# Recurrence products spread over all four quarters of the array, low-rank products alternated, and the first half of each post-norm taken early

## The diff under test

1. In the recurrence, odd pairs f keep the token-side tiles (matrices between tokens, z, u, y, the values turned to tokens) with the heads' halves exchanged: head 2f+e lies on half (e+f) mod 2. Feature-side tiles (keys, state, rates) stay. `cross` makes products with source and destination halves of their own, even f into one bank and odd f into the next, 192 columns each, so that two results share a pair of banks. The banks of z, y, u, the state and the turned y are laid out anew, with other waits; y's products with the values and the state stand beside z's ahead of z's copy, and the chunks' z ends after them.
2. The low-rank products of the two 64-row inputs alternate.
3. In `full_gemm` the last pieces of token tile 1 (4 of them for the output projections, 3 for the FFN ones) do all their first column halves and then all their second; `post` of that tile squares and multiplies the first half when it is there.
4. The order of the end of y (`finish`) against other VectorE work changes, and a small table moves to another address.

```diff
@@ -526,8 +528,9 @@
                     "aak", "ark", "arb", "v", "b", "k"]
         DVE_STEPS = ["Dt", "Et", "D", "R2", "R3", "J", "W", "T", "Aak", "Ark", "Arb"]
         ACT_STEPS = ["P2", "P4", "P8", "R", "F", "F2", "V", "B", "K"]
-        POST_BANK = (2, 3)
-        Z_BANK, U_BANK, Y_BANK, S_BANK, YT_BANK = 0, 1, (6, 7), 4, 5
+        POST, STATE, YT = ((1, 0), (1, 1)), (2, 0), (2, 1)
+        ZY = ((0, 3), (3, 0))
+        FH = FT // 2
...
+            return psum[:, 2 * q:2 * q + 2, FH * CH * i:FH * CH * (i + 1)].rearrange("p b (g n) -> p b g n", n=CH)
+
+        def by_pair(t):
+            return t.rearrange("p (g b) n -> p b g n", b=2)
...
+        def y_at(c):
+            return ZY[0][c % 2], 1
+
+        def u_bank(c):
+            return 2 * ZY[1][c % 2]
+
         def spread(t):
             return t.unsqueeze(1).to_broadcast([P, FT, CH])
+
+        def spread2(t):
+            return t.unsqueeze(1).unsqueeze(1).to_broadcast([P, 2, FH, CH])
 
 
...
+                    for k in range(2):
+                        kk = 2 * pairs[j] + k
+                        c = slice(512 * nh, 512 * nh + 512)
+                        ins = three(psum[:, acc_bank(m, t) + nh, :], ah[:, kk, t * P:(t + 1) * P],
+                                    al[:, kk, t * P:(t + 1) * P], kt_of(w_hi, i0 + j, k)[:, c],
+                                    kt_of(w_lo, i0 + j, k)[:, c], start=j + k == 0,
+                                    stop=j == last and k == 1)
+                    return ins
+
+                tail = [j for j, t in order if t and (last, 1) in order][-TAIL[m % 2]:]
                 for j, t in order:
+                    if t and j in tail:
+                        continue
...
                         pe.wait_ge(lo_done, split_no(i0 + j) + 1)
                         if j < n_ready:
                             pe.wait_ge(ready, base + j + 1)
                     for nh in range(2):
-                        if (j, t) == (last, 1) and nh and m < 3:
-                            norm_tile(m, 0)
-                        for k in range(2):
...
+                if tail:
+                    ins.then_inc(p_half, 1)
+                for j in tail:
+                    if j == last and m < 3:
+                        norm_tile(m, 0)
+                    half_piece(j, 1, 1).then_inc(used, 1)
 
             def feature_strip(i, bank, between=None):
 
...
@@ -1133,11 +1172,9 @@
             pe.wait_ge(shifted, 1)
             pe.wait_ge(l_act, 1)
             for j in range(FT // 2):
-                lora_pair(j, j, slice(0, LORA), wg[0:LORA, 0, :], z_mm)
-            for j in range(FT // 2):
                 if j == 1:
                     pe.wait_ge(fm_out, 2)
-                lora_pair(j, (3, 6, 7)[j], slice(LORA, P), wg[LORA:P, 0, :], a_mm)
+                lora_pairs(j, (j, (3, 6, 7)[j]))
             strip(3)
             pe.wait_ge(l_act, 2)
             pe.wait_ge(z_ev, 3)
...
+            FEAT, TOK = (lambda f, e: rows_of(e)), (lambda f, e: rows_of(e + f))
+
+            def each(bank, lhs, rhs):
 
                 for f in range(FT):
                     for e in range(2):
-                        r = rows_of(e)
-                        ins = pe.matmul(psum[r, bank, CH * f:CH * f + CH], lhs(r, f), rhs(r, f),
-                                        start=True if start is None else start and f == 0,
-                                        stop=True if stop is None else stop and f == FT - 1)
+                        r = TOK(f, e)
+                        ins = pe.matmul(psum[r, bank, CH * f:CH * f + CH], lhs(r, f), rhs(r, f), start=True, stop=True)
+                return ins
+
+            def cross(at, lhs, rhs, src, dst, start=None, stop=None, more=False):
+
+                q, i = at
+                for f in range(FT):
+                    for e in range(2):
+                        r = src(f, e)
+                        c = CH * (FH * i + f // 2)
+                        ins = pe.matmul(psum[dst(f, e), 2 * q + f % 2, c:c + CH], lhs(r, f), rhs(r, f),
+                                        start=True if start is None else start and f < 2,
+                                        stop=True if stop is None else stop and f >= FT - 2, skip_group_check=more)
                 return ins
 
             def V(c, n):
...
 
-            def mm(c, i, lhs, rhs, bank=None):
-                each(2 * c + i if bank is None else bank, lhs, rhs).then_inc(pm[c], 1)
+            def mm(c, i, lhs, rhs):
+                each(2 * c + i, lhs, rhs).then_inc(pm[c], 1)
+
+            def post_pair(c, a, b):
+                cross(POST[0], *a, FEAT, TOK)
+                cross(POST[1], *b, FEAT, TOK).then_inc(pm[c], 2)
 
             def at1(c, i):
                 return lambda r, f: x1[r, c, i, f, :]
...
-                each(2 * c + 1, ar(c, 0), rows64(aT, c)).then_inc(pm[c], 1)
+                cross((c, 0), rows64(aT, c), ar(c, 0), FEAT, TOK)
+                cross((c, 1), ar(c, 0), rows64(aT, c), FEAT, TOK).then_inc(pm[c], 1)
             for c in range(NCH):
                 V(c, "D")
                 each(2 * c, at1(c, 1), at1(c, 0))
...
                     A(c - 1, "K")
-                mm(c, 0, rows64(k_T, c), ar(c, 0), POST_BANK[0])
-                mm(c, 0, rows64(k_T, c), ar(c, 1), POST_BANK[1])
+                post_pair(c, (rows64(k_T, c), ar(c, 0)), (rows64(k_T, c), ar(c, 1)))
 
             def reads_and_v(c):
                 V(c, "Aak")
-                mm(c, 0, rows64(aT, c), ar(c, 1), POST_BANK[0])
                 V(c, "Ark")
-                mm(c, 0, rows64(vT, c), one, POST_BANK[1])
+                post_pair(c, (rows64(aT, c), ar(c, 1)), (rows64(vT, c), one))
 
             def keys(c):
                 if c < NCH - 1:
                     V(c, "Arb")
-                    mm(c, 0, rows64(aT, c), one, POST_BANK[0])
                     A(c, "V")
-                    mm(c, 0, rows64(k_T, c), one, POST_BANK[1])
+                    post_pair(c, (rows64(aT, c), one), (rows64(k_T, c), one))
 
             def turn_y(c):
                 pe.wait_ge(gn_ok, c + 1)
                 if c:
                     pe.wait_ge(y_fin_ok, c)
-                each(YT_BANK, lambda r, f: yc[r, c % 2, f, :], one).then_inc(k_yt, 1)
+                if c < NCH - 2:
+                    pe.wait_ge(k_ss, c + 2)
+                cross(YT, lambda r, f: yc[r, c % 2, f, :], one, TOK, FEAT).then_inc(k_yt, 1)
 
             def out_pieces(order):
                 full_gemm(first["out", 1], order, N_OUT, 2, xh, xl)
...
-                ins = each(Z_BANK, at1(c, 0), rows64(vT, c), start=True, stop=not c)
+                if c:
+                    pe.wait_ge(k_us, c)
+                if c >= 2:
+                    pe.wait_ge(gn_sub, c - 1)
+                cross(z_at(c), at1(c, 0), rows64(vT, c), TOK, TOK, start=True, stop=False)
+                ins = cross(y_at(c), at1(c, 1), rows64(vT, c), TOK, TOK, start=False, stop=not c)
+                if c:
+                    ins.then_inc(k_tok, 1)
+                else:
+                    ins.then_inc(k_z, 1)
                 if c:
                     pe.wait_ge(k_ss, c)
-                    ins = each(Z_BANK, ar(c, 0), state, start=False, stop=True)
-                ins.then_inc(k_z, 1)
-
-                if c >= 2:
-                    pe.wait_ge(gn_sub, c - 1)
-                each(Y_BANK[c % 2], at1(c, 1), rows64(vT, c), start=True, stop=False)
-                if c:
-                    each(Y_BANK[c % 2], ar(c, 1), state, start=False, stop=False)
+                    pe.wait_ge(k_tok, c)
+                    cross(z_at(c), ar(c, 0), state, FEAT, TOK, start=False, stop=False)
+                    cross(y_at(c), ar(c, 1), state, FEAT, TOK, start=False, stop=True).then_inc(k_z, 1)
                 if c < NCH - 1:
                     A(c, "K")
-                    each(S_BANK, rows64(k_T, c), rows64(vT, c), start=True, stop=False)
+                    if c >= 2:
+                        pe.wait_ge(y_fin_ok, c - 1)
+                    cross(STATE, rows64(k_T, c), rows64(vT, c), TOK, FEAT, start=True, stop=False)
                     grams(c + 1)
                 pe.wait_ge(k_zs, c + 1)
-                each(U_BANK, inv(c), z_in).then_inc(k_u, 1)
+                if c:
+                    pe.wait_ge(gn_sub, c)
+                each(u_bank(c), inv(c), z_in).then_inc(k_u, 1)
                 if c < NCH - 1:
                     reads_and_v(c + 1)
                 pe.wait_ge(k_us, c + 1)
                 if c < NCH - 1:
-                    each(S_BANK, rows64(aT, c), u_in, start=False, stop=True).then_inc(k_s, 1)
+                    cross(STATE, rows64(aT, c), u_in, TOK, FEAT, start=False, stop=True).then_inc(k_s, 1)
                 V(c, "Arb")
-                each(Y_BANK[c % 2], at2(c, 0), u_in, start=False, stop=True).then_inc(k_y, 1)
+                cross(y_at(c), at2(c, 0), u_in, TOK, TOK, start=False, stop=True, more=True).then_inc(k_y, 1)
                 if c < NCH - 1:
```

(124 more changed lines are left out.)

11 lines of the change are left out of this document (5 added, 6 removed).

## What the kernel has to compute

```python
def step(state, inp):
    r_t, w_t, k_t, v_t, a_t, b_t = inp
    sa = jnp.einsum('bhij,bhj->bhi', state, a_t)
    state = state * w_t[:, :, None, :] + sa[..., None] * b_t[:, :, None, :] + v_t[..., None] * k_t[:, :, None, :]
    return state, jnp.einsum('bhij,bhj->bhi', state, r_t)
...
mean = jnp.mean(y, axis=-1, keepdims=True)
var = jnp.mean(jnp.square(y - mean), axis=-1, keepdims=True)
y = ((y - mean) * lax.rsqrt(var + RWKV_GN_EPS)).reshape(B, S, PRIMARY_WIDTH) * ln_g + ln_b
...
h = h + rmsnorm(mix, post_mix_g[i])     # and h + rmsnorm(ff, post_ffn_g[i]) after the FFN
```

## Baseline

| | |
|---|---|
| time, median of 3 | 773.31 us (771.53 to 773.51) |
| profiled execution | 773.02 us, span 771.3 us |
| PE busy | 741.0 us, 96% of the span |
| PEld / DVE / ACT / POOL busy | 83% / 58% / 51% / 14% |
| granted TensorE clock, mean | 0.995 |
| chain that ended last | PE 90%, DVE 4%, ACT 3% |
| L1188 (64x64 products) in that chain | 11% |
| DMA, mean | 145 GB/s |

### Its profile

The page is one execution under the profiler, slowest core; times in us unless marked ns, Lnnn a source line. Parts: engine busy times, 40 slices in busy tenths (PEclk is TensorE's granted clock), DMA queues, the critical chain, the costliest instruction groups (busy, mean ns, idle before and its releaser), DMA issues.

```text
span 771.3 us, 15179 instructions
## 1 busy us (share of the span) xinstructions
PE 741.0 (96%) x6549; PEld 637.6 (83%) x6549; DVE 445.2 (58%) x645; ACT 393.8 (51%) x654; POOL 106.6 (14%) x163
## 2 busy tenths in 40 slices
PE   4999998999999999999999999999899999999996
PEld 4789975688888888888888878999788888888885
DVE  4777787647766566433252738533657756656423
ACT  5744766647645555413465436523248554555311
POOL 8120066600000000000300046500000000000000
PEclk9999989999999999999999999999999999999999
DMA  9846710026656555565733430000046565645511
GB/s 303 311 141 212 256 51 2 2 82 222 205 174 200 182 189 193 177 204 164 226 115 110 133 134 11 4 4 4 3 153 202 179 204 169 211 167 209 172 54 56
DMA packets 78277, 111.71 MB, mean 145 GB/s; under 512 B 2124, under 2 KB 64738, under 8 KB 78210
## 3 DMA queue, kind: packets, MB, share of 16 engines
q1 hardware_dynamic: 77090, 107.67, 41.9%
q0 software_dynamic: 976, 3.04, 1.3%
q10 hardware_dynamic: 144, 0.04, 0.0%
HBM read 109.68 MB, written 1.05 MB: 144 GB/s over the span
## 4 chain that ended last, share of the span: by engine, by line
PE 90%; DVE 4%; ACT 3%; DMA 1%; issue 1%; POOL 0%; DVEq 0%; SPq 0%; ACTq 0%
PE ps L1026 19%; PE ps L1188 11%; PE ps L726 11%; PE ps L728 10%; PE ps L727 10%; PE ps L1029 10%; PE ps L1014 8%; PE ps L760 2%; PE ps L846 1%; PE ps L895 1%; PE ps L869 1%; DMA hn<-mem 1%; ACT scores L1412 1%; DVE row_max L1897 1%; PE ps L816 1%
## 5 line engine op out<-in xcount | busy, mean ns | idle before, releaser
L1826 DVE TENSOR_TENSOR w_lo<-w_raw,w_hi 128x2048 fp32r<-128x2048 f32 (+2 forms) x90 | 202.1, 2259 | 83.1 <-ACT w_hi L1360 83.1
L1026 PE MATMUL ps<-x_hi_lo,w_hi 128*128 128x512 f32 x640 | 201.2, 396 | 0.0
L1360 ACT ACTIVATE w_hi<-w_raw 128x2048 fp32r<-128x2048 f32 (+2 forms) x90 | 167.9, 1885 | 38.6 <-PE ps L728 37.2
L1029 PEld LDWEIGHTS ps<-x_hi_lo,w_lo 128*128 128x128 f32 x640 | 120.2, 188 | 28.4
L1029 PE MATMUL ps<-x_hi_lo,w_lo 128*128 128x256 f32 x640 | 125.7, 278 | 0.0
L1026 PEld LDWEIGHTS ps<-x_hi_lo,w_hi 128*128 128x128 f32 x640 | 97.4, 189 | 0.0
L726 PE MATMUL ps<-w_hi,x_hi_lo 128*128 128x512 f32 (+3 forms) x208 | 73.9, 355 | 2.8 <-DVE x_hi_lo L2047 2.0
L728 PE MATMUL ps<-w_hi,x_hi_lo 128*128 128x512 f32 (+3 forms) x208 | 71.9, 346 | 0.0
L727 PE MATMUL ps<-w_lo,x_hi_lo 128*128 128x512 f32 (+3 forms) x208 | 71.9, 346 | 0.0
L726 PE MATMUL ps<-w_hi,hidden_hi 128*128 128x512 f32 x176 | 69.5, 395 | 0.0
L728 PE MATMUL ps<-w_hi,hidden_lo 128*128 128x512 f32 x176 | 69.5, 395 | 0.0
(11 more groups left out here) (365 smaller groups left out, 1018.7 us busy)
## 6 DMA issues: line engine op xcount, KB each, us to landing
w_raw<-w_ffn_in SPq DMA_DIRECT2D x44, 1024.0 KB, 5.1
w_raw<-w_ffn_out SPq DMA_DIRECT2D x22, 1024.0 KB, 5.0
w_raw<-rwkv_w_in SPq DMA_DIRECT2D x11, 1024.0 KB, 5.4
w_raw<-w_out SPq DMA_DIRECT2D x8, 1024.0 KB, 5.1
w_raw<-nsa_w_in SPq DMA_DIRECT2D x6, 1024.0 KB, 14.3
w_raw<-w_mem_kv SPq DMA_DIRECT2D x2, 1024.0 KB, 8.9
w_raw<-nsa_cmp_k_w SPq DMA_DIRECT2D x2, 1024.0 KB, 5.4
w_raw<-nsa_cmp_v_w SPq DMA_DIRECT2D x2, 1024.0 KB, 5.4
```

What stands on the lines that cost most here:

```text
L1026: pe.matmul(psum[:, bank + j, :], kt_of(w_hi, i, k)[:, cols[j]], xx[:, k, :, :].rearrange("p c n -> p (c n)"), start=k == 0, stop=False)
L1029: ins = pe.matmul(psum[:, bank + j, 0:SEQ], kt_of(w_lo, i, k)[:, cols[j]], xh[:, k, :], start=False, stop=k == KD - 1)
L1360: act.activation(w_hi[:, i % SPL, 0:size(i)], raw[:, i % RAW, 0:size(i)], ACT.Copy).then_inc(hi_done, 1)
L1826: dve.tensor_tensor(w_lo[:, i % RAW, 0:size(i)], raw[:, i % RAW, 0:size(i)], w_hi[:, i % SPL, 0:size(i)], ALU.subtract).then_inc(lo_done, 1)
```

## Measured

Change in run time: -0.36%.

The kernel after the change took 769.48 us (median of 15 runs, 767.34 to 772.24) against 772.37 us for the kernel before (771.11 to 773.85, 15 runs). The ratio is 0.9964, with a 95% interval of 0.9952 to 0.9976: faster by 0.36%, about 2.9 us, and not by the 10.8 us that were forecast.

The account below looks back on a forecast made before the run. TensorE itself was taken as the limit in the 64x64-product stage. 773.3 - 2.4 (formation) - 6.5 (recurrence) - 1.0 (low-rank) - 1.1 (joins and end) = 762.3 us; predicted 762.5 us, range 755 to 772.

Parts of the forecast that it names:

- Four quarters halve a group of twelve products: 64x64 products between feature and token tiles: four running side by side take a group from about 0.70 us to 0.35 us.
- The 8 groups at the formation of the chunk matrices: Where the chunk matrices are formed, the first 8 of 46 groups should give 2.4 us.
- Half of 13.3 us, 6.5 us, is gained in the recurrence: Recurrence: only part is gained, as token-side products, evacuations and dependency chains remain; half of 13.3 us taken, 6.5 us.
- the other side: Quarters sharing array rows don't overlap, and new waits cost about 1 us in each of three chunks: about 776 us; slower 0.09.
- 38 fast groups in the recurrence: Of 46 groups counted, 38 lie in the recurrence from 511.5 to 552.6 us.
- The ceiling of 16 us: Most that faster 64x64 groups could give, in chunk formation and recurrence: 46 x 0.35 = 16 us.
- The low-rank products give 1 us: Alternating the low-rank products gives about 1 us.
- The early halves of the post-norms give 0.6 us at the end and 0.5 us at the joins: First Square and gain product move ahead of each join's last matmuls: 0.6 us at the very end, some 0.5 at joins.

## Afterwards

### Why the prediction was wrong

The forecast was 762.5 us, 10.8 us off the time before; the kernel took 769.48 us, 2.9 us off. The main cause of the measured outcome is one that the prediction did not look at. A table of 128 bytes a partition was moved, which shifted the FFN's hidden tiles by 128 bytes, and the FFN's output products then start every 0.227 us instead of every 0.232 us. With the table moved alone the kernel took 768.95 us, 3.1 us less than the kernel before run beside it. With the table left and the hidden tiles shifted 128 bytes the other way it took 770.08 us, 2.8 us less. All the rest of the change sums to about nothing. That the kernel came out faster, and inside the stated range, is therefore luck: the parts that the forecast was added up from do not carry it.

Point by point:

- **Four quarters halve a group of twelve products.** Right: 0.70 us became 0.35 us. The Trainium skill, TensorEngine Tiling (Array Packing), Tiling Modes, lists 4 tiles for the 64x64 configuration; the trace agrees, with groups starting every 0.35 us. The 8 groups at the formation of the chunk matrices gave 2.8 us, where 2.4 us were taken. With the rewritten recurrence alone, they gave 1.0 us in the traced execution, because TensorE stalled 1.56 us in the middle of them.
- **Half of 13.3 us, 6.5 us, is gained in the recurrence.** This step failed: the recurrence came out at 43.4 us, 2.3 us longer than before and not 6.5 us shorter. What was missing in the sum is the cost of the waits that the shared banks force. Two results now lie in one pair of banks. So ScalarE may not copy v while VectorE masks its neighbour, both products of a step must be done before either is masked, and the product that turns y back to features waits until VectorE has read the state. The prediction had such waits only in its sentence on the other side, at 1 us in each of three chunks, tied to quarters that don't overlap. They cost 8.3 us: the kernel before, with these waits alone added, took 782.33 us against 772.87, and its recurrence 49.4 us instead of 41.1. The faster products do give 6.5 us: with the same waits and banks but diagonal quarters only, the recurrence took 49.9 us, with four 43.4 us. That this equals the forecast's number is luck, as half of 13.3 us was a guess and was meant to be what the waits leave. The Trainium skill, PSUM — Partial Sum Buffer, section "PSUM bank collisions raise a hardware error", says that two engines may not use one bank in the same partitions at once, reads included, and has one guard by bank and quadrant of partitions and not by address. That is why these waits can't be dropped; the runs here show their price, and no run shows a collision.
- **38 fast groups in the recurrence.** Two too many: the turned y of the last two chunks stands behind the first products of the output projection, so 36 lie in the stretch that was named. The two gave 0.65 us where they stand.
- **The ceiling of 16 us.** It took the rate of the quarters as free. Two limits showed once TensorE worked in bursts. One is, by its place, the supply of instructions. The page has 52 instruction packets on one queue, about 250 for each if they bring TensorE's 13,098 instructions alone. With the waits filled by a few wide products, packets came 3 to 4 us apart behind a burst. That makes an estimate of 70 instructions a microsecond. Diagonal groups use 48 in 0.70 us, just that rate; four-quarter groups 48 in 0.35 us, twice it. The kernel after stalled 1.7 us in such places of the recurrence and 0.42 us right behind the formation, and with the clock held up 4.0 us. The other is the clock: the kernel after was granted 0.90 over 500 to 550 us, at 1.2 GHz in two stretches, the first around the waits of the first chunk and the second around 1.80 us of waiting for the state. With these waits filled by a few wide products the granted clock stayed at 1.00 and the recurrence took 1.6 us less; a part of what the clock gives is eaten by stalls.
- **The low-rank products give 1 us.** Right: 4.62 us became 3.66 us.
- **The early halves of the post-norms give 0.6 us at the end and 0.5 us at the joins.** Too much at the end, where it is 0.38 us: Square and gain product of the second half, once side by side on different halves, now follow each other on the same bank. At the joins the sign is wrong. Behind each output projection TensorE now waits 0.69 us for VectorE, whose early gain product of 0.68 us stands ahead of the split that TensorE needs, and each of these two joins became 0.27 us longer. The join behind the first FFN did not change: TensorE started the next strip 1.47 us behind the first of its last six output products, and 1.46 us after the change.

The two profiled spans differ by 5.0 us, and that is: -2.9 (output products) -2.8 (formation) +0.5 (inversion) +2.3 (recurrence) -0.65 (the last two turned y) -1.0 (low-rank) +0.5 (joins) -0.4 (end) -0.6 (ahead of the first join, in 175 us where nothing was changed). The medians of 15 runs differ by 2.9 us only. Two of these terms are from one execution and don't repeat. Those first 175 us came out up to 1.5 us apart in kernels that are the same there. And two other kernels with the recurrence of before took 40.1 us for it, so its loss is 2.3 to 3.3 us. Without these two, what is left of the sum besides the output products is about half a microsecond.

### What to carry to other kernels

Before sharing a pair of banks between results to make small products run faster, list who reads each bank, and price every wait that appears by putting the waits alone into the old kernel: here they cost 8.3 us where the faster products gave 6.5. When allocations move, compare the spacing of all large products, not only those that the change means to touch; 128 bytes were worth more than the rewrite. Where a result is handed on early, look at what the engine that takes it now does later. And a rate read off a steady stage (0.35 us a group) held here only for short bursts.

### What the runs showed of the hardware that was not expected

- 512-column products whose 128-column stationary operand is the hidden tile started every 0.232 us with the tile in its first place; with it 128 bytes lower or higher, every 0.227 us. This held in every trace: 0.697 us a three in those with the old address, 0.680 us with a new one. Which alignment counts stays open.
- TensorE ran through an estimated 250 instructions a packet, about 70 a microsecond in a burst; faster bursts ended in stalls of 0.4 to 1.7 us. That the stalls are for instructions is read from their place behind the packets, not shown by a run that makes instructions fewer for the same products.
- Filling waits with 14 wide passes kept the granted clock at 1.00 and the kernel at 769.18 us; filling them with 66 narrow ones kept the clock up too, but the kernel took 771.90 us.
